# Pre-permuted Q and zero-padded K in a dilated-attention decoder block

## The chip, the cores and the metric

One Trainium2 chip (trn2), all 8 of its cores. Each core computes one element of the batch of 8 and runs the same program on its own data. The metric is device time in microseconds of the slowest core.

## The reference

A decoder block on x of shape (8, 2048, 1024) in float32. After an RMS norm, one matrix w_in gives u, v (gated branch), q, k, v_b (attention) and two gates. The part that the change touches is the attention: 16 heads of 64, each evaluated under three dilated causal windows, whose outputs are mixed by their softmax denominators.

```python
DILATED_PATTERNS = ((128, 1), (512, 4), (2048, 16))
def dilated_window_attention(q, k, v, slopes, window, dilation):
    # query t attends t - j*dilation, j = 0..window//dilation
    ...
    scores = einsum(qs, kb)                # within each residue class of the dilation
    bias = -slopes * (dilation * delta)
    scores = where(valid, scores + bias, -inf)
    p = exp(scores - m); den = sum(p)
    out = einsum(p, vb) / den
    return out, m + log(den)
q = q * 64 ** -0.5
y_b = sum over patterns of softmax(lse)[pattern] * out[pattern]
merged = sigmoid(g_a + b0) * (y_a @ w_a_proj) + sigmoid(g_b + b1) * (y_b @ w_b_proj)
x = x + rms_norm(merged @ w_out)
x = x + rms_norm(square(relu(rms_norm(x) @ w_ff1)) @ w_ff2)
```

Every pattern sees at most 128 keys back in its own dilated order, so scores come in blocks of 128 keys by 128 or 256 queries. The mixture by softmax denominators is the sum of the three unnormalised outputs over the sum of the three denominators; the kernel computes that.

## The kernel before

The program is written out by hand in order of issue. A small scheduler (`Sched`) keeps a list of instructions per engine, and puts in front of each the semaphore waits that its named buffers demand; each engine runs its list in order. DMAs are issued from SP or POOL (a DMA that converts float32 to bfloat16 is issued from POOL), and a DMA waits as any instruction does, in its queue's order. A DMA that writes a named buffer waits also for the landing of the last DMA that wrote the same name.

The block runs in stages: norm and transposes of x to hT (channels by 2048 tokens), the gated branch, the attention, the gates and projections, the output projection, and the MLP in four windows of 512 tokens. The attention stage works on one head pair after the other (loop hp = 0 to 7, buffers d = hp % 2). Within a loop:

- 40 score jobs (`emit_s`), 20 for each head hh of the pair: 8 of pattern 0 (dilation 1), 8 of pattern 1 (dilation 4), 4 of pattern 2 (dilation 16). A job fills one PSUM bank: two matmuls of 256 queries (every second job of pattern 1, and one of pattern 0, has 256 and 128), or in pattern 2 four of 128. ACT takes the exponential to Et (2 buffers), DVE multiplies by the bias table EBh into PT (7 buffers).
- Three jobs later the product with V (`emit_pv`): V carries a column of ones, so that row 64 of the result is the denominator. ACT copies (pattern 0) or DVE adds (patterns 1 and 2, lines 550 and 554) the result into acc, in token order.
- After the last product of a head: the denominators go out to HBM, come back as 16 rows (`norm`, SP), ACT inverts them by logarithm and exponential (lines 563 and 564) and they go back (`norm2`), and two loads broadcast them to 64 rows for a DVE product (`fin`). These run some 1, 5, 10 and 13 jobs later, for head 1 in the next loop.
- Beside every second job one item of preparation for the next pair hp+1 (`prep_items`): the load of bias table and weights; four projections of V, four of K, six groups of V transposes (line 444), four projections of Q. The weights wqkv are three DMAs on POOL (line 410) into the buffer of the next pair's parity; all three write the same name.
- At every tenth job one copy step (`conv`): an MLP weight block is loaded as bfloat16 into stg (2 buffers, POOL) and stored to HBM (SP); 32 steps in all.

The score matmul takes K as stationary operand and Q as moving operand, over 128 partitions that hold both heads. Q is stored twice, once per head, with the other head's 64 partitions zero (QZ): ACT evicts each Q projection in two halves of 64 partitions with the scale 0.125 (line 423), and K in one piece (line 427). For patterns 1 and 2 both operands are read in place with a step of 4 or 16 tokens:

```python
if p == 1:
    c, n = kb // 4, kb % 4
    s = 512 * n + c
    return T[:, s:s + 4 * (128 * nblk - 1) + 1:4]
return T[:, kb:SEQ:16]
```

All matmuls but the transposes stand at line 213 in the profile (the helper `mm`), so rows are told apart by their tiles.

## Time and profile before

| | us |
|---|---|
| median of 2 runs (1595.76 and 1750.71) | 1673.24 |
| the profiled execution | 1594.16 |
| its span on the slowest core (core 6) | 1592.6 |
| spans of the 8 cores | 1576.3 to 1592.6 |

The profile is of one execution, on its slowest core. A busy share is the part of the span in which an engine works; matmul records have modelled ends, so that they overlap: the distance from one start to the next says more than the length. A group of instructions is named out<-moving,stationary for a matmul and out<-in for the rest. PEclk is the TensorE clock that was granted, as a share of 2.4 GHz. Idle time of an engine is put down to what ended it.

### The profile page before, as it was taken

To read this page: it belongs to the slowest core of one execution; us is meant where nothing else is said; L and a number is where in the kernel's file an instruction comes from. 1 tells how busy PE (TensorE), PEld (TensorE's weight loads), DVE (VectorE), ACT (ScalarE), POOL (GpSimd) and SP (SyncE) were. 2 spreads that over 40 slices of the span, in tenths; PEclk is the share of its full clock that TensorE was granted. 3 is DMA by queue.
4 is the path that set the end of the run, shared out by engine and by line. 5 is a ranking of instruction groups with operands and counts; after the bars stand their busy time and mean duration, and the time that the engine had idled before them with its cause. 6 is when DMAs were issued, how large, how long until landed. Compare 5 with 4: busy or idle time off the path is not lost.

```text
span 1592.6 us, 23073 instructions; the slowest of 8 cores (1576.3 to 1592.6 us)
## 1 busy us (share of the span) xinstructions
PE 1343.9 (84%) x7092; PEld 689.8 (43%) x7092; DVE 656.9 (41%) x1136; ACT 696.3 (44%) x1351; POOL 119.9 (8%) x175
## 2 busy tenths in 40 slices
PE   1597836988988978987299999869999999999994
PEld 1233323545555545554144444324444444444442
DVE  3574560455755655666222332333205404502402
ACT  3323203666666666565055555444314414413302
POOL 1110001001000001000111110000000000000000
PEclk9999978989989989987599999879999999999997
DMA  8830017245556446433574442224344553533531
GB/s 176 163 37 1 0 24 113 24 114 102 106 110 107 117 87 119 118 82 101 95 92 45 41 40 27 93 66 158 116 150 164 180 185 124 194 133 146 199 133 79
DMA packets 116376, 165.71 MB, mean 104 GB/s; under 512 B 79616, under 2 KB 90768, under 8 KB 108048
## 3 DMA queue, kind: packets, MB, share of 16 engines
q0 software_dynamic: 96960, 104.88, 32.1%
q1 hardware_dynamic: 19296, 59.36, 11.5%
q8 instruction: 60, 0.98, 0.3%
q14 instruction: 60, 0.49, 0.1%
HBM read 174.44 MB, written 25.43 MB: 125 GB/s over the span
## 4 chain that ended last, share of the span: by engine, by line
PE 66%; DMA 12%; DVE 11%; issue 5%; ACT 4%; DVEq 0%; ACTq 0%; SPq 0%; POOL 0%; POOLq 0%
PE pst L213 64%; DMA sb_denbc<-den_scr 3%; DMA sb_xt<-x 2%; DVE sb_acc L554 2%; DMA sb_dsm<-den_scr 2%; DVE sb_bst L307 1%; DVE sb_big L310 1%; DVE sb_tmpm L340 1%; DMA den_scr<-sb_acc 1%; DVE sb_t L696 1%; DMA sb_wqkv<-w_in 1%; DVE sb_acc L550 1%; DMA sb_wg<-w_in 1%; PE pst L743 1%; ACT sb_gv L304 1%
## 5 line engine op out<-in xcount | busy, mean ns | idle before, releaser
L213 PE MATMUL pst<-sb_h2T,sb_big 128*128 128x512 bf16 x1024 | 228.6, 382 | 2.6 <-ACT sb_h2T L734 1.3
L213 PE MATMUL pst<-sb_hT,sb_w2b 128*128 128x512 bf16 x1024 | 223.9, 379 | 3.0 <-DVE sb_hT L775 1.5
L213 PE MATMUL pst<-sb_QZ,sb_KT 128*128 128x256 bf16 (+1 forms) x768 | 195.5, 365 | 31.8 <-ACT sb_Et L515 30.2
L213 PE MATMUL pst<-sb_hT,sb_wqkv 128*128 128x512 bf16 x768 | 201.7, 412 | 20.4 <-DMA sb_wqkv<-w_in 20.0
L515 ACT ACTIVATE sb_Et<-pst 128x512 bf16<-128x512 f32 x320 | 177.1, 566 | 88.0 <-PE pst L213 42.7
L213 PEld LDWEIGHTS pst<-sb_h2T,sb_big 128*128 128x128 bf16 x1024 | 100.4, 98 | 124.1 <-issue 8.6
L213 PEld LDWEIGHTS pst<-sb_hT,sb_w2b 128*128 128x128 bf16 x1024 | 99.4, 98 | 121.9 <-issue 4.8
L775 DVE TENSOR_TENSOR sb_hT<-sb_hT 128x512 bf16<-128x512 bf16 x128 | 50.2, 421 | 226.3 <-ACT sb_hT L773 226.0
L213 PE MATMUL pst<-sb_hT,sb_wg 128*128 128x512 bf16 x512 | 117.9, 384 | 28.0 <-DMA sb_wg<-w_b 28.0
L213 PE MATMUL pst<-sb_PT,sb_vaug 128*65 128x128 bf16 (+1 forms) x816 | 111.5, 260 | 35.2 <-DVE sb_acc L554 9.3
L525 DVE TENSOR_TENSOR sb_PT<-sb_Et,sb_EBh 128x512 bf16<-128x512 bf16 x176 | 73.4, 425 | 153.5 <-ACT sb_Et L515 151.5
L213 PEld LDWEIGHTS pst<-sb_hT,sb_wqkv 128*128 128x128 bf16 x768 | 81.5, 107 | 114.5 <-issue 46.1
L213 PEld LDWEIGHTS pst<-sb_PT,sb_vaug 128*65 128x65 bf16 x816 | 83.0, 123 | 74.3 <-issue 49.9
L213 PEld LDWEIGHTS pst<-sb_QZ,sb_KT 128*128 128x128 bf16 x768 | 83.0, 125 | 74.3 <-issue 44.3
L773 ACT ACTIVATE sb_hT<-pst 128x512 bf16<-128x512 f32 x128 | 72.9, 595 | 85.4 <-PE pst L213 85.2
L789 ACT ACTIVATE sb_yaT<-pst 128x512 f32<-128x512 f32 x32 | 19.1, 597 | 181.9 <-PE pst L213 181.9
L650 ACT ACTIVATE sb_sg<-pst,sb_bg 128x512 f32<-128x512 f32 x64 | 43.4, 678 | 110.4 <-PE pst L213 110.4
L213 PEld LDWEIGHTS pst<-sb_hT,sb_wg 128*128 128x128 bf16 x512 | 50.6, 99 | 90.0 <-issue 31.0
L657 DVE TENSOR_TENSOR sb_tA<-pst,sb_sg 128x512 f32<-128x512 f32 x32 | 22.1, 692 | 132.3 <-ACT sb_sg L653 116.9
L550 DVE TENSOR_TENSOR sb_acc<-pst,sb_acc 65x512 f32<-65x512 f32 x64 | 69.4, 1085 | 0.1
L554 DVE TENSOR_TENSOR sb_acc<-pst,sb_acc 65x512 f32<-65x512 f32 x64 | 67.3, 1051 | 2.9 <-PE pst L213 0.5
L213 PE MATMUL pst<-sb_hT,sb_wua 128*128 128x512 bf16 x256 | 58.9, 385 | 5.0 <-ACT sb_yaT L360 5.0
(100 smaller groups left out, 1478.3 us busy)
## 6 DMA issues: line engine op xcount, KB each, us to landing
sb_big<-w_bf POOLq DMA_DIRECT2D x32, 1024.0 KB, 6.5
sb_w2b<-w_bf POOLq DMA_DIRECT2D x32, 1024.0 KB, 6.2
sb_stg<-w POOLq DMA_DIRECT2D x32, 512.0 KB, 5.5
w_bf<-sb_stg SPq DMA_DIRECT2D x32, 512.0 KB, 3.9
sb_xt<-x SPq DMA_DIRECT2D x16, 512.0 KB, 7.0
sb_denbc<-den_scr SPq DMA_DIRECT2D x32, 256.0 KB
sb_xo<-x SPq DMA_DIRECT2D x16, 512.0 KB, 4.2
out<-sb_xo SPq DMA_DIRECT2D x16, 512.0 KB, 2.9
```

Of the source, the lines that this page charges most:

```text
L213: S.op("pe", lambda e: e.matmul(out, lhsT=lhsT, rhs=rhs, start=start, stop=stop, skip_group_check=True), reads=reads, writes=writes, signa ...
L304: S.op("act", lambda e, hf=hf, pk=pk: e.activation(out=gv[:, 512 * hf:512 * hf + 512], in_=ps[pk + hf][:, :], func=AF.Gelu_apprx_tanh), re ...
L307: S.op("dve", lambda e, hf=hf: e.bn_stats(out=bst[:, 6 * hf:6 * hf + 6], in_=gv[:, 512 * hf:512 * hf + 512]), reads=[f"gv{hf}"], writes=[" ...
L515: S.op("act", lambda e: e.activation(out=Et[es][:, 0:W], in_=ps[bank][:, 0:W], func=AF.Exp), reads=[], writes=[PK[bank], f"Et{es}"])
L525: S.op("dve", lambda e: e.tensor_tensor(out=PT[ptb][:, :].rearrange("p (a q) -> p a q", q=256), in0=Et[es][:, :].rearrange("p (a q) -> p a ...
L550: S.op("dve", lambda e: e.tensor_tensor(out=av, in0=ps[bank][0:65, :].rearrange("p (n i) -> p n i", n=4), in1=av, op=ALU.add), reads=[], w ...
L554: S.op("dve", lambda e: e.tensor_tensor(out=av, in0=ps[bank][0:65, :].rearrange("p (r i) -> p r i", r=4), in1=av, op=ALU.add), reads=[], w ...
L650: S.op("act", lambda e, j=j, cb=cb, po=po: e.activation(out=sg[j][:], in_=ps[po + j][:, :], func=AF.Exp, scale=-1.0, bias=bg[:, 8 * j + cb ...
L657: S.op("dve", lambda e, po=po: e.tensor_tensor(out=tA[:], in0=ps[po + 2][:, :], in1=sg[0][:], op=ALU.mult), reads=["sg0"], writes=[PK[po + ...
L773: S.op("act", lambda e, fb=fb, pk=pk: e.activation(out=hid[:, fb, :], in_=ps[pk][:, :], func=AF.Relu), reads=[], writes=[PK[pk], f"hid{fb}"])
L775: S.op("dve", lambda e, fb=fb: e.tensor_tensor(out=hid[:, fb, :], in0=hid[:, fb, :], in1=hid[:, fb, :], op=ALU.mult), reads=[], writes=[f" ...
L789: S.op("act", lambda e, cb=cb, pk=pk: e.activation(out=fT[:, cb, :], in_=ps[pk][:, :], func=AF.Copy), reads=[], writes=[PK[pk], f"fT{cb}"])
```

## The change

Q is kept once for both heads (Qn, scaled) and copied at the start of each loop into two further buffers in the order of patterns 1 and 2 (QP1 by DVE, QP2 by ACT), so that the moving operand is contiguous in every pattern. The zero halves are now in K (KZ, one per head), so the K projection is evicted in two halves and the Q projection in one piece. K, the stationary operand, is still read with steps of 4 and 16. The weights of the projections have one buffer (wqkv1) instead of two, with the load of pair hp+2 as the last item of loop hp, and the copy steps of the MLP weights are half as large and twice as many.

```diff
@@ -187,25 +187,26 @@
 
     cvn = [0]
 
-    def conv_w1(fq, h):
+    def conv_w1(fq, q):
         def f(stg):
             b = cvn[0] % 2
             cvn[0] += 1
-            S.dma("pool", lambda e: e.dma_start(out=stg[b][:].rearrange("p (k c) -> p k c", k=4),
-                                                in_=w1_d[:, 4 * h:4 * h + 4, 512 * fq:512 * fq + 512]), f"stgl{b}", writes=[f"stg{b}"])
-            S.dma("sp", lambda e: e.dma_start(out=w1s_d[fq][:, 2048 * h:2048 * h + 2048], in_=stg[b][:]), f"stgs{b}",
+            S.dma("pool", lambda e: e.dma_start(out=stg[b][:].rearrange("p (k c) -> p k c", k=2),
+                                                in_=w1_d[:, 2 * q:2 * q + 2, 512 * fq:512 * fq + 512]), f"stgl{b}", writes=[f"stg{b}"])
+            S.dma("sp", lambda e: e.dma_start(out=w1s_d[fq][:, 1024 * q:1024 * q + 1024], in_=stg[b][:]), f"stgs{b}",
                   reads=[f"stg{b}"], writes=["w1s"])
         return f
 
-    def conv_w2(cb, h2):
+    def conv_w2(cb, q):
         def f(stg):
             b = cvn[0] % 2
             cvn[0] += 1
-            S.dma("pool", lambda e: e.dma_start(out=stg[b][:], in_=w2_d[2 * cb + h2]), f"stgl{b}", writes=[f"stg{b}"])
-            S.dma("sp", lambda e: e.dma_start(out=w2s_d[cb][:, 2048 * h2:2048 * h2 + 2048], in_=stg[b][:]), f"stgs{b}",
+            S.dma("pool", lambda e: e.dma_start(out=stg[b][:], in_=w2_d[2 * cb + q // 2][:, 1024 * (q % 2):1024 * (q % 2) + 1024]),
+                  f"stgl{b}", writes=[f"stg{b}"])
+            S.dma("sp", lambda e: e.dma_start(out=w2s_d[cb][:, 1024 * q:1024 * q + 1024], in_=stg[b][:]), f"stgs{b}",
                   reads=[f"stg{b}"], writes=["w2s"])
         return f
-    conv = [conv_w1(fq, h) for fq in range(8) for h in range(2)] + [conv_w2(cb, h2) for cb in range(8) for h2 in range(2)]
+    conv = [conv_w1(fq, q) for fq in range(8) for q in range(4)] + [conv_w2(cb, q) for cb in range(8) for q in range(4)]
     S.dma("sp", lambda e: e.dma_start(out=ident[:], in_=ident_d[:, :]), "c0a", writes=["ident"])
     S.dma("sp", lambda e: e.dma_start(out=identf[:], in_=identf_d[:, :]), "c0b", writes=["identf"])
 
@@ -371,15 +372,16 @@
     YA = [f"ya{c}_{w}" for c in range(8) for w in range(4)]
     with ExitStack() as ph:
         EBh = [sb(ph, f"EBh{i}", [128, 10, 128], BF16) for i in range(2)]
-        QZ = [[sb(ph, f"QZ{i}_{hh}", [128, SEQ], BF16) for hh in range(2)] for i in range(2)]
-        KT = [sb(ph, f"KT{i}", [128, SEQ], BF16) for i in range(2)]
+        Qn = [sb(ph, f"Qn{i}", [128, SEQ], BF16) for i in range(2)]
+        QP = [sb(ph, f"QP{p}", [128, SEQ], BF16) for p in (1, 2)]
+        KZ = [[sb(ph, f"KZ{i}_{hh}", [128, SEQ], BF16) for hh in range(2)] for i in range(2)]
         VT = sb(ph, "VT", [128, SEQ], BF16)
         vaug = [sb(ph, f"vaug{i}", [128, 48, 2, 65], BF16) for i in range(2)]
         NET, NPT, LAG = 2, 7, 3
-        stg = [sb(ph, f"stg{i}", [128, 2048], BF16) for i in range(2)]
+        stg = [sb(ph, f"stg{i}", [128, 1024], BF16) for i in range(2)]
         Et = [sb(ph, f"Et{i}", [128, 512], BF16) for i in range(NET)]
         PT = [sb(ph, f"PT{i}", [128, 512], BF16) for i in range(NPT)]
-        wqkv = [sb(ph, f"wqkv{i}", [128, 8, 384], BF16) for i in range(2)]
+        wqkv1 = sb(ph, "wqkv", [128, 8, 384], BF16)
         norm_base = nc.sbuf_base
         accs = [sb(ph, f"acc{i}", [128, SEQ], F32) for i in range(2)]
         denbc = sb(ph, "denbc", [64, 1024], F32)
@@ -388,13 +390,7 @@
         SB_, AB_ = [2, 3, 4], [5, 6, 7]
 
         def tokapN(T, p, kb, nblk):
-            if p == 0:
-                return T[:, 128 * kb:128 * kb + 128 * nblk]
-            if p == 1:
-                c, n = kb // 4, kb % 4
-                s = 512 * n + c
-                return T[:, s:s + 4 * (128 * nblk - 1) + 1:4]
-            return T[:, kb:SEQ:16]
+            return T[:, 128 * kb:128 * kb + 128 * nblk]
 
         sctr = [0]
         actr = [0]
@@ -406,9 +402,6 @@
 
             def load():
                 S.dma("sp", lambda e: e.dma_start(out=EBh[d][:], in_=eb_d[:, 10 * hp:10 * hp + 10, :]), f"ebh{d}", writes=[f"EBh{d}"])
-                for j in range(3):
-                    S.dma("pool", lambda e, j=j: e.dma_start(out=wqkv[d][:, :, 128 * j:128 * j + 128], in_=wblk(win_d, 16 + 8 * j + hp)),
-                          f"wqkv{d}", writes=[f"wqkv{d}"])
             items.append(load)
 
             def proj(j, w):
@@ -416,16 +409,16 @@
                     pk = pctr[0] % 2
                     pctr[0] += 1
                     for kc in range(8):
-                        mm(ps[pk][:, :], wqkv[d][:, kc, 128 * j:128 * j + 128], hT[:, kc, 512 * w:512 * w + 512], kc == 0, kc == 7,
-                           [f"wqkv{d}"] + HT[4 * w:4 * w + 4], [PK[pk]], kc == 7)
+                        mm(ps[pk][:, :], wqkv1[:, kc, 128 * j:128 * j + 128], hT[:, kc, 512 * w:512 * w + 512], kc == 0, kc == 7,
+                           ["wqkv"] + HT[4 * w:4 * w + 4], [PK[pk]], kc == 7)
                     if j == 0:
+                        S.op("act", lambda e: e.activation(out=Qn[d][:, 512 * w:512 * w + 512], in_=ps[pk][:, :], func=AF.Copy,
+                                                           scale=0.125), reads=[], writes=[PK[pk], f"Qn{d}"])
+                    elif j == 1:
                         for hh in range(2):
                             S.op("act", lambda e, hh=hh: e.activation(
-                                out=QZ[d][hh][64 * hh:64 * hh + 64, 512 * w:512 * w + 512], in_=ps[pk][64 * hh:64 * hh + 64, :],
-                                func=AF.Copy, scale=0.125), reads=[], writes=[PK[pk], f"QZ{d}_{hh}"])
-                    elif j == 1:
-                        S.op("act", lambda e: e.activation(out=KT[d][:, 512 * w:512 * w + 512], in_=ps[pk][:, :], func=AF.Copy),
-                             reads=[], writes=[PK[pk], f"KT{d}"])
+                                out=KZ[d][hh][64 * hh:64 * hh + 64, 512 * w:512 * w + 512], in_=ps[pk][64 * hh:64 * hh + 64, :],
+                                func=AF.Copy), reads=[], writes=[PK[pk], f"KZ{d}_{hh}"])
                     else:
                         S.op("act", lambda e: e.activation(out=VT[:, 512 * w:512 * w + 512], in_=ps[pk][:, :], func=AF.Copy),
                              reads=[], writes=[PK[pk], "VT"])
@@ -459,18 +452,33 @@
             while deferred and (force or deferred[0][0] <= gs[0]):
                 deferred.pop(0)[1]()
 
+        def load_w(hp):
+            for j in range(3):
+                S.dma("pool", lambda e, j=j: e.dma_start(out=wqkv1[:, :, 128 * j:128 * j + 128], in_=wblk(win_d, 16 + 8 * j + hp)),
+                      "wqkv", writes=["wqkv"])
+
         its0 = prep_items(0)
+        load_w(0)
         its0[0]()
         for i in range(2):
             S.op("dve", lambda e, i=i: e.memset(vaug[i][:].rearrange("p a b c -> p (a b) c")[:, :, 64:65], 1.0),
                  reads=[], writes=[f"vaug{i}"])
-            S.op("dve", lambda e, i=i: e.memset(QZ[i][0][64:128, :], 0.0), reads=[], writes=[f"QZ{i}_0"])
-            S.op("dve", lambda e, i=i: e.memset(QZ[i][1][0:64, :], 0.0), reads=[], writes=[f"QZ{i}_1"])
+            S.op("dve", lambda e, i=i: e.memset(KZ[i][0][64:128, :], 0.0), reads=[], writes=[f"KZ{i}_0"])
+            S.op("dve", lambda e, i=i: e.memset(KZ[i][1][0:64, :], 0.0), reads=[], writes=[f"KZ{i}_1"])
         for it in its0[1:]:
             it()
+        load_w(1)
         for hp in range(8):
             d = hp % 2
             nxt = prep_items(hp + 1) if hp < 7 else []
+            if hp < 6:
+                nxt.append(lambda hp=hp: load_w(hp + 2))
+            S.op("dve", lambda e, d=d: e.tensor_copy(out=QP[0][:, :].rearrange("p (c j) -> p c j", c=4),
+                                                     in_=Qn[d][:, :].rearrange("p (j c) -> p c j", c=4)),
+                 reads=[f"Qn{d}"], writes=["QP1"])
+            S.op("act", lambda e, d=d: e.activation(out=QP[1][:, :].rearrange("p (r i) -> p r i", r=16),
+                                                    in_=Qn[d][:, :].rearrange("p (i r) -> p r i", r=16), func=AF.Copy),
+                 reads=[f"Qn{d}"], writes=["QP2"])
             sjobs, pvjobs = [], []
             for hh in range(2):
                 eb0 = 5 * hh
@@ -509,8 +517,9 @@
                 cw = 256 if p < 2 else 128
                 nk = len(sj["kbs"])
                 for i, (kb, nblk) in enumerate(sj["kbs"]):
-                    mm(ps[bank][:, cw * i:cw * i + 128 * nblk], tokap(KT[d], slice(0, 128), p, kb), tokapN(QZ[d][hh], p, kb, nblk),
-                       i == 0, True, [f"KT{d}", f"QZ{d}_{hh}"], [PK[bank]], i == nk - 1)
+                    qsrc, qk = (Qn[d], f"Qn{d}") if p == 0 else (QP[p - 1], f"QP{p}")
+                    mm(ps[bank][:, cw * i:cw * i + 128 * nblk], tokap(KZ[d][hh], slice(0, 128), p, kb), tokapN(qsrc, p, kb, nblk),
+                       i == 0, True, [f"KZ{d}_{hh}", qk], [PK[bank]], i == nk - 1)
                 W = cw * (nk - 1) + 128 * sj["kbs"][-1][1]
                 S.op("act", lambda e: e.activation(out=Et[es][:, 0:W], in_=ps[bank][:, 0:W], func=AF.Exp),
                      reads=[], writes=[PK[bank], f"Et{es}"])
@@ -597,7 +606,7 @@
                 if si % 2 == 1 and ni < len(nxt):
                     nxt[ni]()
                     ni += 1
-                if si % 10 == 5 and conv:
+                if si % 5 == 2 and conv:
                     conv.pop(0)(stg)
             while ptr < len(pvjobs):
                 emit_pv(pvjobs[ptr])
```

## Rows read from the trace of the kernel before

**Rows 1.** The page: busy us, share, instructions by engine
```profile
PE 1343.9 (84%) x7092; PEld 689.8 (43%) x7092; DVE 656.9 (41%) x1136; ACT 696.3 (44%) x1351; POOL 119.9 (8%) x175
```

**Rows 2.** The page: the chain that ended last, by engine
```profile
PE 66%; DMA 12%; DVE 11%; issue 5%; ACT 4%; DVEq 0%; ACTq 0%; SPq 0%; POOL 0%; POOLq 0%
```

**Rows 3.** Stages of loop 2: us, busy PE PEld DVE ACT POOL, PEclk, DMA share, GB/s
```profile
404.10:429.40 25.30, 25.20 (x139) 14.66 (x138) 15.32 (x31) 15.21 (x31) 0.74 (x1) 0.94 0.45 111
429.40:446.20 16.80, 11.86 (x120) 8.81 (x119) 9.14 (x18) 12.84 (x22) 3.78 (x5) 0.96 0.66 97
446.20:460.20 14.00, 14.00 (x63) 7.54 (x62) 8.52 (x18) 9.49 (x18) 0.35 (x1) 0.81 0.69 132
460.20:467.60 7.40, 5.41 (x37) 3.62 (x36) 5.91 (x9) 3.46 (x6) 0.74 (x1) 0.84 0.49 73
```

**Rows 4.** PE in order of time: start us, us, instruction; patterns 0, 1, 2
```profile
408.40 0.38 PE L213 MATMUL pst<-sb_QZ,sb_KT 128*128 128x256 bf16 x2
408.62 0.55 PE L213 MATMUL pst<-sb_PT,sb_vaug 128*65 128x256 bf16 x4
...
422.34 0.62 PE L213 MATMUL pst<-sb_QZ,sb_KT 128*128 128x256 bf16 x2
422.79 0.56 PE L213 MATMUL pst<-sb_PT,sb_vaug 128*65 128x256 bf16 x4
...
425.26 1.11 PE L213 MATMUL pst<-sb_QZ,sb_KT 128*128 128x128 bf16 x4
426.19 0.57 PE L213 MATMUL pst<-sb_PT,sb_vaug 128*65 128x256 bf16 x4
```

**Rows 5.** Groups of PE by shape: count, busy us, mean ns; V transposes
```profile
L444 PE MATMUL pst<-sb_ident,sb_VT 128*128 128x128 bf16 x384 | 30.3, 222 | 2.2 <-ACT sb_vaug L448 1.7 <-ACT sb_KT L427 0.4
```

**Rows 6.** Groups of ACT and DVE by shape
```profile
L423 ACT ACTIVATE sb_QZ<-pst 64x512 bf16<-64x512 f32 x64 | 37.8, 591 | 26.7 <-PE pst L213 23.1 <-ACT sb_QZ L423 0.4
...
L448 ACT ACTIVATE sb_vaug<-pst 128x1024 bf16<-128x1024 bf16 x48 | 48.9, 1020 | 0.5
...
L267 DVE COPY sb_hT<-pst 128x1024 bf16<-128x1024 bf16 x16 | 10.9, 683 | 0.7 <-PE pst L264 0.7
```

**Rows 7.** POOL in order of time, and the weight loads to landing
```profile
278.57 0.88 POOL L410 DMA_DIRECT2D sb_wqkv<-w_in  x1 [5.09 <-PE pst L213]
288.47 0.88 POOL L410 DMA_DIRECT2D sb_wqkv<-w_in  x1 [4.17 <-DMA sb_wqkv<-w_in]
...
444.53 0.87 POOL L410 DMA_DIRECT2D sb_wqkv<-w_in  x1 [5.01 <-DMA sb_wqkv<-w_in]
...
DMA to landing us min/median/max: 4.2/5.4/6.4
```

**Rows 8.** The chain in order of time: the first weight loads
```profile
231.20 6.36 DMA sb_wqkv<-w_in
238.08 4.23 DMA sb_wqkv<-w_in
243.19 4.45 DMA sb_wqkv<-w_in
```

**Rows 9.** Windows from first V to first Q projection, loops 0, 1, 5, 6
```profile
281.80:321.90 40.10, 35.90 (x248) 22.55 (x246) 19.61 (x43) 26.91 (x50) 2.50 (x3) 0.97 0.20 30
343.10:385.00 41.90, 36.03 (x249) 22.64 (x247) 23.05 (x46) 27.35 (x52) 4.87 (x6) 0.95 0.57 110
...
592.10:633.30 41.20, 36.08 (x248) 22.64 (x247) 23.07 (x46) 27.40 (x52) 3.72 (x5) 0.96 0.56 105
654.10:694.00 39.90, 35.78 (x247) 22.57 (x246) 22.79 (x46) 27.21 (x52) 1.59 (x3) 0.97 0.36 96
```

**Rows 10.** The page: loads of MLP weights: KB each, us to landing
```profile
sb_stg<-w POOLq DMA_DIRECT2D x32, 512.0 KB, 5.5
```

**Rows 11.** Busy us behind two waits for weights; PEclk is the granted clock
```profile
247.80:253.60 5.80, 5.80 (x14) 2.00 (x15) 0.00 (x0) 0.60 (x1) 0.87 (x1) 0.50 0.63 62
...
791.90:796.30 4.40, 4.34 (x11) 1.61 (x12) 0.00 (x0) 0.67 (x1) 0.87 (x1) 0.50 0.92 151
```

## The prediction

> **What bounds the kernel now.** Read the page first: of the span of 1592.6 us (the table above) TensorE is busy 84% [rows 1], and two thirds of the chain that ended last is TensorE's own work [rows 2]. That is an average over stages. The change lies in the attention stage, about 232 to 768 us, eight loops of one head pair each, so I read next the busy times by stage of one loop [rows 3]. The reader is to see four parts. In the first (25.3 us: the V and K projections of the next pair, with the jobs of head 0) PE is busy 25.2 us. In the second (16.8 us: transposes of V, first jobs of head 1) PE has 11.9 us and ACT 12.8. In the third (14.0 us: Q projections) PE is busy throughout, at a mean clock of 0.81. The fourth is the 7.4 us from the last Q projection to the next loop's first V projection, where DVE is busiest with 5.9 us. So PE time taken out of the first and third parts shortens a loop; out of the other two, little.
>
> Then the single matmuls of the score jobs [rows 4], by the distance from a job's start to that of the next instruction. Pattern 0 reads Q contiguously: two matmuls of 256 columns in 0.22 us (408.40 to 408.62). Pattern 1 reads every 4th column: the same shapes take 0.45 us. Pattern 2 reads every 16th: four matmuls of 128 columns, again 512 in all, take 0.93 us.
>
> **The change part by part.** *Contiguous Q.* Per pattern 1 job 0.45 - 0.22 = 0.23 us goes for 512 columns, 0.17 for the short jobs of 384 (three quarters of it); per pattern 2 job 0.93 - 0.22 = 0.71. K stays strided as the stationary operand; the 384 V transposes, two thirds of them with a strided stationary operand, occupy PE for 30.3 us, 0.08 us each [rows 5], so the stride costs on the moving side. A head has 4 long and 4 short jobs of pattern 1 (1.6 us) and 4 of pattern 2 (2.8 us); a pair 8.8 us, of which the path sees: in the first part eight pattern 1 and two pattern 2 jobs, 1.6 + 1.4 = 3.0; the other two pattern 2 jobs open the second part, 1.4 at most, and I count 0.9, as ACT and DVE take over there; the four pattern 1 jobs that follow count nothing; in the third part four pattern 1 jobs, two of them at half clock (0.4), and two of pattern 2 (1.4): 1.8. The last two jobs fall into the fourth part, which a new wait covers (below). So 5.7 us a loop, 40 us over the seven loops that project. Bounds: 4.4 to 8.8 a loop.
>
> The Trainium skill has a rule against half of this: SBUF — State Buffer, section "Door 1: The DMA port swizzle", says in its remark on cachelines that reads at full bandwidth need two hits per 16-byte line, so bf16 may be strided by 8 elements for free. By it pattern 1, at 4 elements, loses nothing today, and the sum would come out 14 us higher (2.0 us a loop). The trace disagrees: 0.45 against 0.22 us [rows 4]; the measurement decides.
>
> *Zeros in K instead of Q.* Q's eight half-height evictions of 0.59 us [rows 6] become four whole ones, K's four whole ones eight halves; by the halves' price that is four more, 2.4 us of ACT work, in the first part, 15.2 + 2.4 = 17.6 us, against PE's 25.3 - 3.0 = 22.3. PE still leads; nothing is paid. If ACT did lead now and then, up to 1 us a loop.
>
> *Two copies at the head of each loop.* 128x2048, strided reads: no such row. ACT takes 1.02 us for 128x1024, DVE's copy 0.68 [rows 6], so 2.0 and 1.4 us, up to 1.5 times that for the stride. They are issued ahead of the loop's first exponentials and products, and PE would wait behind those. In loops 0 to 6 the new wait below covers them. In loop 7 nothing does; there the faster jobs gain about as much. I count zero, between -3 and +4 us.
>
> *One weight buffer instead of two.* This decides. Today the three loads of a pair's weights go into the other buffer a loop ahead; one is issued at 444.53, in the middle of loop 2, long before its use [rows 7]. After, loads for pair hp+2 may start only when PE has finished the last Q projection of pair hp+1, near the loop's end, and PE needs all three for the V projection in the 4th job of the next loop: today 7.4 us later [rows 3]. The three run one after another: POOL waits for each to land before it issues the next, 4 us at a time [rows 7], because all write one tile. At the start of the stage PE waits for just such a triple: 6.36, 4.23, 4.45 and the issues between, 231.20 to the first matmul near 247.8: 16.6 us [rows 8]. With half a microsecond (my estimate) from PE's end to POOL's issue that is 17.1, of which 7.4 are covered: 9.7 us of new idle time per loop, six times, 58 us. In loop 0 the loads can start where POOL issues one today, at 278.57; that triple's third is issued at 288.47 and lands after the least time, 4.2 to 4.3: near 292.8 [rows 7], against 281.8, where the projections start now [rows 9]: 11 us. Together 69 us. Bounds of a triple: 14.2 us (this one) and 3 x 6.4 + 2 x 0.55 = 20.3 (the slowest landing); by the median landing of 5.4 it is 17.3. I take the 16.6, as there too little else is in flight.
>
> Behind that waiting matmul in PE's queue stands everything; ACT and DVE run dry. In POOL's queue the loop's copies of the MLP weights stand behind the loads; the store of the first of these stands on SP ahead of the store of the inverted sums and the loads of the denominators for head 1. The first copy is issued some 12.5 us after the first load and lands 5.5 us later [rows 10], at about 18; the denominators follow at about 23 to 25; DVE wants them in job 9, about 9 us after PE resumes, at 26. It just fits: 0, at worst 2 us a loop.
>
> *The clock.* After waits of this kind the granted clock stayed at 0.50 (1.2 GHz) for 5.8 us of projections, and for 4.4 us in a later stage [rows 11]; half of that is lost, 2.2 to 2.9 us. Today's loop start pays about 0.5 (its clock is 0.84 [rows 3]). Net 2.0 a loop, 14 us over seven; bounds 0 and 20.
>
> *What leaves the middle of the loop.* The triples now load during the second part of loops 1 to 5. From first V to first Q projection those five took from 41.9 (loop 1) to 41.2 us (loop 5), mean 41.1; loops 0 and 6, without a triple there, 40.1 and 39.9 [rows 9]. So 1.1 us a loop, 5.5 us, come back.
>
> *Halved copies of the MLP weights.* 64 instead of 32, same bytes, on POOL and SP; POOL is busy 8% of the span [rows 1]. Nothing on the path.
>
> **Sum.** Against the profiled execution's 1594.2 us (span 1592.6): + 69 + 14 - 40 - 5.5 = +37.5, so 1632 us. The runs shown took 1595.76 and 1750.71; the profiled execution stands beside the lower one, and their median lies between two executions and is not used. About 2% is what a measurement of this kernel can tell from no change: faster is below 1562, slower above 1626.
>
> **Rivals.**
> 1. *The loads cost their quiet price.* Triples of 14.2 (-2.4 us x 6 = -14), a warm clock after 2.5 us (-5), both pattern 2 jobs of the second part felt in full (-3.5) give 1609: within 2%. For it: the 14.2 us triple ran inside this stage. Against: eight cores load at once, and the other triples took longer.
> 2. *More is lost.* Triples of 17.5 (+5), ACT leads in the K projections (+7), denominators late by 1 us a loop (+7): 1651.
> 3. *Faster: the loads are hidden.* If POOL's three loads overlapped, one landing of 5.4 us and two issues would fit in the 7.4 us; no wait, no cold clock: 1594 - 40 - 5.5 = 1548. The turn comes where wait and clock together fall under 45.5/7 = 6.5 us a loop, a triple of about 11.4 us. No triple is that short, and POOL's rows show the waits between them.
> 4. *The change doesn't do what it says:* the time sits in K's strided weight loads. Then the 40 us stay, and it is 1672. Rows 5 speak against it.
>
> **How the numbers follow.** Forecast case (1618 to 1645) 0.42, rival 1 (1593 to 1618) 0.28, rival 2 0.18, rival 3 0.08, rival 4 0.04. The range runs from 1592, the lower end of rival 1, to 1662, past rival 2's 1651, and leaves out rivals 3 and 4 and some of the tails. Slower by over 2%: three quarters of the forecast case, rivals 2 and 4 and rounding: 0.52. Within 2%: 0.40. Faster: 0.08.
>
> **What would show it.** In the profile after: seven waits of PE for the weight loads, 9 to 11 us each, where today there is one of 20; POOL waiting between the loads at loop starts; the clock at 0.50 just behind each; score matmuls of patterns 1 and 2 at the distance of pattern 0's, job for job 0.22 us; the first part, without its wait, about 20 to 22 us; the middle of loops 1 to 5 near 40 us less what the jobs gain. I am wrong if PE does not wait for the weights, if the waits are under 5 us, or if strided jobs keep their distances.

## The result, and the profile after

The changed kernel takes 1649.19 us (median of 11 runs), the kernel before 1595.5 us (median of 10 runs beside them): a ratio of 1.032 with a 95% interval of 1.028 to 1.036, so some 51 us slower. The ratio leaves out runs in which one die ran at a lower clock; the 1673 us that stand ahead of the prediction contain one. The profiled execution took 1645.45 us, with a span of 1643.9 us on core 4, against 1594.2 and 1592.6. The forecast of 1632 us, 37.5 us slower, had the direction and the wait that causes it, and was 14 us short.

From the page of the kernel after, the busy time of the engines, the chain by engine, and the loads of the MLP weights:

```profile
PE 1293.9 (79%) x6971; PEld 666.0 (41%) x7092; DVE 665.5 (40%) x1144; ACT 723.8 (44%) x1359; POOL 139.3 (8%) x207
...
PE 60%; DMA 17%; DVE 10%; issue 7%; ACT 5%; DVEq 0%; SPq 0%; ACTq 0%; POOL 0%; POOLq 0%
...
sb_stg<-w POOLq DMA_DIRECT2D x64, 256.0 KB, 4.9
```

Against [rows 1], PE has 50.0 us less to do, and the span is 51.3 us longer. (The trace lacks 121 matmul records of this core, as x6971 against x7092 shows; the six cores that have them all in both traces come to the same 50 us in the mean.) Against [rows 2], the chain has 6 points less of PE and 5 more of DMA. The change made PE's work shorter, as it says, and put 101 us of idle time beside it, 65 of them the new waits for weights below.

Loop 2 by stage, to be held against [rows 3] and, in the next two lines, loops 0 and 1 from first V to first Q projection against [rows 9]; the last line is the start of loop 2 once more, by itself, against [rows 11] (columns as there):

```profile
435.50:458.80 23.30, 21.77 (x128) 13.00 (x132) 9.58 (x22) 14.74 (x30) 1.41 (x2) 0.90 0.46 104
458.80:476.20 17.40, 10.38 (x118) 7.86 (x117) 10.51 (x20) 13.62 (x24) 2.11 (x3) 0.94 0.44 83
476.20:488.20 12.00, 11.73 (x64) 6.82 (x65) 7.22 (x16) 7.60 (x15) 0.71 (x1) 0.80 0.48 126
488.20:505.60 17.40, 3.65 (x35) 2.34 (x33) 10.56 (x16) 7.76 (x8) 4.05 (x5) 0.69 0.64 79
...
297.50:335.70 38.20, 32.74 (x243) 21.11 (x247) 18.02 (x39) 27.91 (x51) 3.52 (x5) 0.90 0.43 82
367.30:405.80 38.50, 32.12 (x243) 20.76 (x247) 20.10 (x41) 28.27 (x53) 3.52 (x5) 0.94 0.49 99
...
435.50:440.00 4.50, 4.26 (x13) 2.12 (x15) 0.00 (x0) 0.81 (x2) 0.39 (x1) 0.50 0.53 121
```

The third part is 2 us shorter. The first is not: [rows 3] counts it from 404.10, but the first V projection of that loop loads its weights 1.9 us later,

```profile
405.96 0.36 PEld L213 LDWEIGHTS pst<-sb_hT,sb_wqkv 128*128 128x128 bf16 x2
```

and from there it is 23.4 us, against 23.3 now. The fourth has grown from 7.4 to 17.4 us, with PE busy for 3.65 of them. Loop 2 itself starts behind such a wait, with the granted clock at 0.50, 1.2 GHz (last line). In the first part PE is no longer busy throughout: 21.77 of 23.30 us.

POOL in order of time at the end of that loop, and PE's waits for the weights in the whole span (us in total, times, longest us); the answer to [rows 7] and [rows 8]:

```profile
488.69 0.88 POOL L457 DMA_DIRECT2D sb_wqkv<-w_in  x1 [10.10 <-PE pst L214]
493.69 0.88 POOL L457 DMA_DIRECT2D sb_wqkv<-w_in  x1 [4.12 <-DMA sb_wqkv<-w_in]
500.26 0.88 POOL L457 DMA_DIRECT2D sb_wqkv<-w_in  x1 [5.69 <-DMA sb_wqkv<-w_in]
...
PE pst L214 <- DMA sb_wqkv<-w_in: 85.7, 8, 20.3
```

The first load waits for PE's last Q projection, each later one for the one before, and PE resumes at 505.60, 17 us after the first issue. Of eight waits one, 20.3 us, is the start of the stage, which stood there before; the other seven come to 65.4 us, 9.3 each.

PE in order of time, a job of pattern 0, one of pattern 1 and one of pattern 2, each with the next instruction, against [rows 4]:

```profile
442.01 0.38 PE L214 MATMUL pst<-sb_Qn,sb_KZ 128*128 128x256 bf16 x2
442.23 0.60 PE L214 MATMUL pst<-sb_PT,sb_vaug 128*65 128x128 bf16 x5
...
444.56 0.38 PE L214 MATMUL pst<-sb_QP,sb_KZ 128*128 128x256 bf16 x2
444.77 0.60 PE L214 MATMUL pst<-sb_PT,sb_vaug 128*65 128x128 bf16 x5
...
454.64 0.41 PE L214 MATMUL pst<-sb_QP,sb_KZ 128*128 128x128 bf16 x4
454.89 0.38 PE L214 MATMUL pst<-sb_PT,sb_vaug 128*65 128x256 bf16 x2
```

Pattern 1 went from 0.45 to 0.21 us, pattern 2 from 0.93 to 0.25, beside 0.22 for pattern 0. K, still strided as stationary operand, can cost no more than the last 0.03; pattern 2 also has four matmuls in a job instead of two.

ACT's groups by shape, the evictions of K in halves and Q in one piece, and the copy to the order of pattern 2, against [rows 6]; then DVE's copy (count, least/median/largest ns):

```profile
L419 ACT ACTIVATE sb_KZ<-pst 64x512 bf16<-64x512 f32 x64 | 37.7, 590 | 12.5 <-PE pst L214 9.5
...
L479 ACT ACTIVATE sb_QP<-sb_Qn 128x2048 bf16<-128x2048 bf16 x8 | 32.1, 4016 | 0.1
...
L415 ACT ACTIVATE sb_Qn<-pst 128x512 bf16<-128x512 f32 x32 | 19.1, 597 | 30.2 <-PE pst L214 29.8
...
L476 DVE COPY sb_QP<-sb_Qn x8: 1194/1204/1595, 283.7 to 768.5; 128x2048 bf16<-128x2048 bf16 x8
```

### The profile page after: what moved, and what is told of

Its sections match the earlier page's. It is cut to its first block, busy times and chain, and to the rows that moved or that the text cites. A ratio compares the mean times of both kernels' runs of the same rounds, so it can differ in the third digit from the quotient of the medians.

```text
span 1643.9 us, 23177 instructions; the slowest of 8 cores (1624.8 to 1643.9 us)
## 1 busy us (share of the span) xinstructions
PE 1293.9 (79%) x6971; PEld 666.0 (41%) x7092; DVE 665.5 (40%) x1144; ACT 723.8 (44%) x1359; POOL 139.3 (8%) x207
## 4 chain that ended last, share of the span: by engine, by line
PE 60%; DMA 17%; DVE 10%; issue 7%; ACT 5%; DVEq 0%; SPq 0%; ACTq 0%; POOL 0%; POOLq 0%
PE pst L214 58%; DMA sb_wqkv<-w_in 8%; DMA sb_denbc<-den_scr 2%; DMA sb_xt<-x 2%; DMA sb_dsm<-den_scr 2%; DVE sb_acc L563 2%; DVE sb_bst L308 1%; DVE sb_big L311 1%; DVE sb_tmpm L341 1%; DMA den_scr<-sb_dsm 1%; DVE sb_t L705 1%; DMA den_scr<-sb_acc 1%; PE pst L752 1%; ACT sb_Et L524 1%; ACT sb_vaug L441 1%
## 5 line engine op out<-in xcount | busy, mean ns | idle before, releaser
L214 PEld LDWEIGHTS pst<-sb_PT,sb_vaug 128*65 128x65 bf16 x816 | 75.2, 118 | 91.2 <-issue 88.4
L214 PE MATMUL pst<-sb_QP,sb_KZ 128*128 128x128 bf16 (+1 forms) x512 | 75.7, 254 | 28.0 <-ACT sb_Et L524 27.2
L423 ACT ACTIVATE sb_VT<-pst 128x512 bf16<-128x512 f32 x32 | 19.1, 597 | 124.8 <-PE pst L214 124.8
L214 PE MATMUL pst<-sb_hT,sb_wua 128*128 128x512 bf16 x250 | 66.7, 426 | 5.5 <-ACT sb_yaT L361 5.0
L559 DVE TENSOR_TENSOR sb_acc<-pst,sb_acc 65x512 f32<-65x512 f32 x64 | 69.7, 1089 | 0.1
L214 PEld LDWEIGHTS pst<-sb_QP,sb_KZ 128*128 128x128 bf16 x512 | 48.7, 133 | 50.4 <-issue 36.1
```

What stands on the lines that cost most here:

```text
L214: S.op("pe", lambda e: e.matmul(out, lhsT=lhsT, rhs=rhs, start=start, stop=stop, skip_group_check=True), reads=reads, writes=writes, signa ...
L423: S.op("act", lambda e: e.activation(out=VT[:, 512 * w:512 * w + 512], in_=ps[pk][:, :], func=AF.Copy), reads=[], writes=[PK[pk], "VT"])
L559: S.op("dve", lambda e: e.tensor_tensor(out=av, in0=ps[bank][0:65, :].rearrange("p (n i) -> p n i", n=4), in1=av, op=ALU.add), reads=[], w ...
```

## The experiments

For each run I took the four parts from the projections in the trace, from the first weight load to the end of the last matmul: means over the eight cores, of seven loops (six for the fourth part), in us. All ratios are to the kernel before, run beside.

| run | ratio, 95% interval | first | second | third | fourth |
|---|---|---|---|---|---|
| before | 1 | 24.0 | 16.3 | 13.5 | 7.3 |
| after | 1.032, 1.028 to 1.036 | 23.2 | 15.9 | 11.1 | 17.1 |
| e2 one buffer only | 1.041, 1.037 to 1.044 | 25.0 | 15.5 | 12.7 | 17.1 |
| e7 half steps only | 1.013, 1.003 to 1.022 | 25.2 | 16.1 | 13.1 | 8.9 |
| e8 zeros in K only | none | 24.0 | 16.2 | 13.6 | 7.3 |
| e3 after, strided Q | 1.049, 1.046 to 1.051 | 24.9 | 16.2 | 13.1 | 17.0 |
| e4 after, copies once | 1.031, 1.028 to 1.035 | 23.2 | 15.7 | 10.9 | 17.2 |
| e9 after, whole steps | 1.025, 1.022 to 1.028 | 22.5 | 15.7 | 10.9 | 17.2 |
| e1 early loads | 1.011, 1.006 to 1.016 | 25.5 | 18.3 | 11.5 | 8.0 |
| e5 e1, late stores | 1.000, 0.998 to 1.001 | 25.0 | 16.0 | 10.9 | 8.8 |
| e6 after, late stores | 1.038, 1.034 to 1.041 | 22.4 | 15.4 | 10.5 | 18.2 |
| e10 early loads, whole | 0.996, 0.994 to 0.998 | 25.6 | 15.9 | 10.9 | 8.3 |
| e11 e10, DVE copies | 0.995, 0.993 to 0.997 | 26.4 | 15.9 | 10.8 | 8.2 |
| e12 e10, strided Q | 0.999, 0.996 to 1.002 | 25.9 | 16.2 | 13.1 | 6.7 |
| e13 loads in mid-loop | 0.982, 0.979 to 0.984 | 23.2 | 15.9 | 11.0 | 8.6 |
| e14 e13, late denominators | 0.979, 0.976 to 0.982 | 21.5 | 15.6 | 12.3 | 8.4 |
| e15 before, late denominators | 0.994, 0.991 to 0.996 | 23.9 | 13.7 | 12.4 | 10.6 |
| e16 e13, strided Q | 0.992, 0.989 to 0.995 | 25.8 | 16.0 | 13.0 | 6.7 |

**The wait alone.** e2 is the kernel before with a single weight buffer:

```diff
-                        mm(ps[pk][:, :], wqkv[d][:, kc, 128 * j:128 * j + 128], ...
+                        mm(ps[pk][:, :], wqkv1[:, kc, 128 * j:128 * j + 128], ...
+            if hp < 6:
+                nxt.append(lambda hp=hp: load_w(hp + 2))
```

> The kernel before with one change: a single weight buffer, its loads issued as the last item of a loop, as in the changed kernel; strided Q, zeros in Q and full copy steps stay. Theory: the wait and the clock come in full, 70 + 14, less up to 5 us for the loads that leave the middle of the loop: 1595 + 80 = 1675 us. Rival: strided matmuls and the den round trips left slack that takes up half of it: 1635 us.

Measured: 1658.7 us, some 64 us more, between the two. Loop 2 by stage on its slowest core (columns as above):

```profile
436.00:460.80 24.80, 24.78 (x128) 13.98 (x129) 11.52 (x24) 13.48 (x27) 1.48 (x2) 0.92 0.58 131
460.80:476.40 15.60, 11.74 (x118) 8.80 (x117) 8.90 (x17) 12.79 (x22) 0.01 (x1) 1.00 0.32 70
476.40:489.60 13.20, 13.20 (x63) 7.31 (x62) 8.15 (x18) 9.47 (x18) 0.00 (x0) 0.87 0.27 81
489.60:507.90 18.30, 5.38 (x36) 3.25 (x34) 8.66 (x13) 4.55 (x8) 4.14 (x5) 0.64 0.65 77
```

The fourth part grows as in the changed kernel. The second and third shrink by 0.8 and 0.9 us in the mean: with the triple gone from the loop's middle the DMA share there is 0.32 and 0.27, against 0.66 and 0.69 in [rows 3]. That the loads themselves held PE up is not shown, for the third part at least: PE is busy throughout in both kernels, and what differs is the granted clock, 0.86 in the mean before and 0.93 in e2. The first part grows by 1.0 us, the colder clock behind the wait: over its first 4.5 us the granted clock is 0.55 in the mean, against 0.76 before.

**The contiguous Q with the wait in place.** e3 is the changed kernel with Q read by strides from Qn and no copies; e4 makes the copies in loop 0 alone.

```diff
-                    qsrc, qk = (Qn[d], f"Qn{d}") if p == 0 else (QP[p - 1], f"QP{p}")
+                    qsrc, qk = Qn[d], f"Qn{d}"
```

> The changed kernel with Q read in place with steps of 4 and 16 and without the two copies at the head of the loop; all else as changed. Theory: 5.7 us a loop come back on PE in seven loops (+40), loop 7 loses its copies (-5): 1649 + 35 = 1684 us. Rival: the contiguous reading was worth little, since ACT, DVE and the round trips of the denominators held the loops: 1655 us or less.

> The changed kernel with the two copies of Q made in loop 0 alone: later loops read the order of loop 0's Q for patterns 1 and 2, so that part of the scores is that of another pair. This measures what the copies cost. Theory: in loops 0 to 6 the wait for weights covers them, only loop 7 shows them: 1649 - 5 = 1644 us. Rival: they delay each loop by their 4 us on ACT: 1649 - 30 = 1619 us.

Measured: e3 1670.27 us, 1.6% above the changed kernel, so contiguous Q and copies together are worth 26 us there. e4 took 1641.67 us, a ratio within 0.1% of the changed kernel's: under the wait the copies cost nothing that can be measured.

**The edits costed at nothing.** e7 is the kernel before with 64 half copy steps, e8 the kernel before with the zeros in K and Q kept once, strided. e9 is the changed kernel with 32 whole steps (to find the room, the denominators' tile is 32x64 instead of 16x128):

```diff
-                if si % 5 == 2 and conv:
+                if si % 10 == 5 and conv:
```

> The kernel before with one change: the copies of the MLP weights in 64 half steps. Theory: the 11 us by which strided Q in the changed kernel was slower than the kernel before with one buffer come from here (64 DMAs more on POOL and SP, SP held before loads): 1594 + 8 = 1602 us. Rival: nothing, as forecast: 1594 us, and the 11 us come from the zeros in K.

> The kernel before with one change: zeros in K instead of Q, Q kept once and read in place with steps. ACT evicts K in halves during the first part and Q in one piece in the third. Theory: PE leads both parts, so nothing moves: 1594 us, within 0.5%. Rival: ACT holds the K projections back by 1 us a loop: 1602 us.

> The changed kernel with the MLP weights copied in 32 whole steps, as before (the inverted sums lie in 32 rows of 64 instead of 16 of 128, to make room). Theory: the half steps hold SP before loads that have not landed; alone they cost 1.3%, here part of that lies under the wait for weights: a ratio of 1.024 to the kernel before, 1630 us, and SP waits for such loads a few times instead of 20. Rival: in the changed kernel they cost nothing, 1.032.

Measured: e8's lowest run took 1592.65 us (no ratio is on record) and its parts are those of before: zeros in K cost nothing that shows. e9 took 1631.58 us, 0.76% or 12 us below the changed kernel. e7 says the same with a wide interval, 0.3 to 2.2%. SP's waits for the load of a copy step (us in total, times, longest us), in the kernel before, the changed kernel, e7 and e9, in this order:

```profile
SPq L99 <- DMA sb_stg<-w: 34.0, 2, 32.4
```

```profile
SPq L99 <- DMA sb_stg<-w: 159.9, 20, 65.6
```

```profile
SPq L99 <- DMA sb_stg<-w: 85.0, 16, 30.3
```

```profile
SPq L99 <- DMA sb_stg<-w: 67.6, 2, 64.7
```

Two waits became 16 to 20. SP serves the denominators' round trip too, in order: a store that waits for its load holds back what stands behind it. For the denominators of head 1, which fall into the first part, the load that broadcasts them leaves SP 3.2 us after ACT's inversion in the changed kernel and 1.6 in e9, and DVE stands 2.4 and 0.6 us a loop for them (means over cores and loops). Of e9's 12 us, 4 lie behind the last Q projection (888.3 us to the program's end after the change, 884.7 in e9, 883.3 before), 5 in the first parts. What the denominators' other tile does by itself was not run; e7, which keeps the old tile, points the same way.

**The wait taken away.** e1 gives the weights of V, K and Q a name each and loads each third right behind the last projection that reads it:

```diff
-                           ["wqkv"] + HT[4 * w:4 * w + 4], [PK[pk]], kc == 7)
+                           [f"wqkv{j}"] + HT[4 * w:4 * w + 4], [PK[pk]], kc == 7)
+                    if w == 3 and hp < 7:
+                        load_w(hp + 1, j)
```

> The changed kernel, but each third of the single weight buffer (V, K, Q columns) has its own name and is reloaded for the next pair as soon as its last projection of this pair is issued, so that V's load has most of a loop. Theory (the late load is what costs): the seven waits of 9 to 11 us (70 us) and the half clock behind them (14 us) go, 1649 - 84 = 1565 us, and PE stands at about 7 us between the last Q and the next V projection. Rival A: the copies at the head of each loop, 4.0 us on ACT, were hidden by the wait and now cost as in loop 7, about 4 us in each of seven loops: 1593 us. Rival B: the wait was not the cause of the loss but filled up with work that was late anyway: above 1620 us.

Measured: 1607.45 us, and none of the theories has it. PE waits once for weights in the whole span, but SP now stands for copy steps:

```profile
SPq L99 <- DMA sb_stg<-w: 223.0, 30, 46.4
```

The loads wait on POOL for PE, the copy steps' loads stand behind them, their stores stand on SP, and the denominators behind those: the second part is 2 us longer. So e5 issues each store one step later, and e6 does so in the changed kernel:

> The kernel of the first experiment (loads of the weights split and early) with one more edit: the store of each copy step of the MLP weights is issued on SP one step later, when its load has landed. Theory: in the first experiment SP stood 223 us (30 times) before loads of MLP weights that POOL could no longer issue ahead, and the denominators' DMAs stood behind; with the stores late, the first part falls from 25.4 to about 22 us and the second from 18.3 to about 16: 5 us a loop in seven loops and a few in the last, 1607 - 38 = 1570 us. Rival: the two parts were held by the copies of Q on ACT and DVE and by ACT and DVE work that PE no longer hides: 1600 us or more.

> The changed kernel with the stores of the copy steps one step later and nothing else. Theory: SP's waits before loads of MLP weights (160 us, 20 times, against 34 us, twice, before) go; most lie under the wait for weights, so that only the first and second part and loop 7 gain, 1 us a loop and 3 in the last: a ratio to the kernel before of 1.026, 1636 us. Rival: the stores were what held loop 7 and the second part, 15 us or more: 1628 us or less. Or nothing moves: 1645 us.

Measured: e5 1590.87 us, 17 less than e1 but short of what was hoped. e6 1649.27 us, no gain: its first three parts are 0.5 to 0.8 us shorter each, and the fourth 1.1 longer, a wait that takes back what stands ahead of it. Nor did the late stores take SP's waits away, as the theory had it; in e6:

```profile
SPq L99 <- DMA sb_stg<-w: 121.2, 18, 65.9
```

Behind the last Q projection e6 needs 892.5 us, 4 more than the changed kernel. So e6 doesn't test what those waits cost; that rests on e9 and e7. e10 is e1 with whole steps, e11 puts both copies on DVE, e12 reads Q by strides.

> Weights reloaded early by thirds (as in the first experiment) and whole copy steps: what is left of the change is contiguous Q, its copies and the zeros in K. Theory: the waits for weights and SP's waits are gone, the contiguous reads give 3 us in the first and 2 in the third part, the copies cost 1.5 at the loop's head and 5 in loop 7: 1591 - 7 x 3.5 + 5 = 1571 us. Rival: PE's gain ends at DVE and the denominators anyway (in the fifth run the first part took 25 us without strides), and the copies of Q take the rest: 1590 us.

> As the run before, with both copies of Q on DVE; ACT's copy took 4.0 us, DVE's 1.2. Theory: ACT's 4.0 us stand ahead of the first exponentials of each loop and PE waits for these; DVE takes 1.2 to 2 us for it: 1 to 2 us less a loop, 1560 us, or 10 us under the run before. Rival: DVE, which leads at the loop's end, passes its longer queue on to PE: no better than the run before.

> As the run before last (early loads, whole steps) with Q read in place with steps and no copies: the difference is what contiguous Q is worth when no wait for weights covers anything. Theory: 5.7 us a loop as forecast, less the copies' 1.5 and 5 in loop 7: 25 us more than with contiguous Q, 1595 us, the time of the kernel before. Rival: less than 10 us between the two.

Measured: 1586.55, 1589.65 and 1588.48 us. The engine of the copies makes no difference, and between e10 and e12 the contiguous Q is worth 0.3%, 5 us, by ratios whose intervals overlap: it is not told apart from nothing. It still saves 2.2 us in the third part; 1.6 go back in the fourth, where no wait covers the copies any more, and the first part is hardly shorter. Why, e10's first parts show by loop (0, 1, 3, 6; columns as above):

```profile
274.60:296.90 22.30, 22.30 (x134) 13.31 (x133) 9.53 (x25) 15.85 (x31) 1.65 (x2) 0.89 0.40 76
330.70:356.10 25.40, 22.11 (x129) 12.63 (x128) 13.42 (x29) 16.00 (x33) 1.63 (x2) 0.90 0.51 119
...
453.20:481.80 28.60, 23.29 (x133) 13.36 (x132) 14.47 (x30) 16.09 (x33) 1.65 (x2) 0.87 0.47 106
...
642.10:665.40 23.30, 21.32 (x134) 12.66 (x132) 12.89 (x28) 15.85 (x33) 0.53 (x1) 0.94 0.55 135
```

PE's own work is 21 to 23 us in each, but loops 1 to 5 are up to 6 us longer. Two things meet there alone: loads of the next weights and denominators of the pair before. Loop 0 has the loads and no such denominators, loop 6 the denominators and no loads, and both take 22 to 23 us. In loop 3 of e10, in order of time, a load of weights and the second load of the denominators:

```profile
465.29 0.89 POOL L399 DMA_DIRECT2D sb_wqkv<-w_in  x1 [18.71 <-PE pst L213]
...
466.82 0.53 SPq L578 DMA_DIRECT2D sb_denbc<-den_scr  x1
...
476.15 1.22 DVE L585 TENSOR_TENSOR sb_ytmp<-sb_acc,sb_denbc 64x1024 bf16<-64x1024 f32 x1 [5.26 <-DMA sb_denbc<-den_scr]
...
478.04 0.50 PE L213 MATMUL pst<-sb_PT,sb_vaug 128*65 128x256 bf16 x2 [5.31 <-DVE sb_PT L538]
```

The denominators arrive 9.3 us after their issue; DVE stands 5.26 us for them, and PE 5.31 for DVE. From issue to use this load takes 7.6 to 8.2 us in loops 1 to 5 (means over the cores) and 4.6 in loop 6. e13 moves the loads to the 37th and 39th job of a loop, behind its last copy step; e14 also reads the denominators 2 to 3 jobs later, and e15 does that alone, in the kernel before. e16 is e13 with the strided Q.

```diff
-                    if w == 3 and hp < 7:
-                        load_w(hp + 1, j)
+                if si == 36 and hp < 6:
+                    load_w(hp + 2, 2)
+                    load_w(hp + 2, 1)
+                if si == 38 and hp < 6:
+                    load_w(hp + 2, 0)
```

> Edit: the kernel of e10 (three weight buffers by thirds, whole copy steps), but the loads of the V and K weights of the next loop but one are issued on POOL at the 37th job of the loop and those of the Q weights at the 39th, instead of right behind the last projection that reads them. Theory, that in loops 1 to 5 the early loads collide with the round trip of the denominators of the second pair of heads (first part 25 to 29 us there against 22 in loop 0 without early loads): the first part falls to about 22.5 us in every loop, six times some 2.5 us are gained, 1572 us, ratio 0.986. Rival, that the first part is long there for the denominators' own latency: first part stays at 25 to 28 us and the time within 4 us of 1586, ratio 0.995.

> Edit: the kernel of e13 with the denominators read later: the second step of normalisation 7 jobs behind the first instead of 5, the last steps 13 and 16 jobs behind instead of 10 and 13. Theory, that the contiguous Q's gain is lost in DVE's wait for the denominators' DMA, with everything queued behind it: the wait of DVE for that tile falls from some 42 us to under 15, first part about 21.5 us, 1562 us, ratio 0.980. Rival, that this wait hides behind other work: the wait falls and the time stays within 5 us of e13.

> Edit: the kernel before with only the later denominators of e14. Control for e14. Theory, that the wait for the denominators costs only where Q's scores are short: within 5 us of the kernel before, ratio 0.997 to 1.003. Rival, that it costs in both kernels alike: as many us gained here as from e13 to e14, some 8 to 10 us, ratio 0.994.

> Edit: the kernel of e13 with Q read by strides as before the change (no copies, Q's scores as the kernel before has them); e13 ran at 0.982 of the kernel before with the contiguous Q. Theory, that the early loads' collision hid the contiguous Q's gain between e10 and e12: here the strided Q costs most of the forecast's 5.7 us in each of 7 loops, first part 25 against 23.2 and third part 13.3 against 11, 1595 us, ratio 0.998. Rival, that the contiguous Q is worth only some 5 us wherever no wait for weights stands behind it: 1575 us, ratio 0.985.

Measured: e13 1569.99 us, 1.8% faster than the kernel before, as its theory had it. The same pair of instructions in its loop 3, and its first parts of loops 1 and 3:

```profile
468.96 0.53 SPq L578 DMA_DIRECT2D sb_denbc<-den_scr  x1
472.68 1.22 DVE L585 TENSOR_TENSOR sb_ytmp<-sb_acc,sb_denbc 64x1024 bf16<-64x1024 f32 x1 [0.51 <-DMA sb_denbc<-den_scr]
...
336.30:358.80 22.50, 21.74 (x133) 12.73 (x132) 13.03 (x28) 15.64 (x33) 0.74 (x1) 0.92 0.50 126
...
453.60:476.90 23.30, 22.76 (x132) 13.24 (x131) 12.83 (x27) 15.85 (x33) 0.74 (x1) 0.88 0.62 139
```

3.7 us from issue to use instead of 9.3, and 4.5 to 5.0 in the mean of the cores, loop by loop. e14 took 1566.42 us, a ratio whose interval overlaps e13's, and DVE's wait did not fall (29.8 us in e13, 33.8 in e14): its theory fell, though the first part came to the 21.5 us it named; the third grew by 1.3. e15 took 1590.17 us, 0.65% below the kernel before: its theory, no gain, fell too, and its rival's 0.994 came. There PE idles 1.9 us in the second part instead of 4.5, and in the third, behind it, the granted clock is 1.00 in the mean instead of 0.86. e16 took 1583.14 us: 1.0%, or 16 us, above e13, between the theory's 25 and the rival's 5. e16's first part is 25.8 us, longer than the 24.0 of before with the same strided Q, so not all of the 16 us is Q's. ACT's waits for the denominators, in e13 and e16:

```profile
ACT sb_dsm L570 <- DMA sb_dsm<-den_scr: 24.6, 11, 9.7
```

```profile
ACT sb_dsm L570 <- DMA sb_dsm<-den_scr: 42.3, 16, 8.8
```

In the first parts of loops 1 to 6 ACT stands 2.6 us for them in e16, 0.7 in e13 and 0.4 before (means over the cores): 1.9 us a loop, about what e16's first part is too long by. As an estimate from these, some 4 or 5 of the 16 us are left for Q and its copies; no run separates them.

Against the kernel before, e1, e5 and e10 to e14 and e16 have one gain that has nothing to do with Q: the first V projection of the stage waits for one load instead of three, and starts 8 to 12 us earlier (246.1 us before, 237.8 in e13, 235.5 in e16). Some 8 of e13's 29 us are that.

## Why the prediction was right or wrong

Two steps of the prediction failed by what they cost. "Nothing on the path" for the halved copies put a term at nothing by POOL's busy share, and it measured +12 us (point 7). The -40 us for the contiguous Q counted 0.9 us a loop in the second part that never reached the path, and the whole term measured -25 us (point 4). The waits for weights, which decide the direction, came as worked out.

The total splits by runs that differ in one part: one buffer +64 us (before to e2), contiguous Q with zeros in K and copies -25 (e2 to e9, 1.041 to 1.025), half steps +12 (e9 to after); these add up to the +51 by the way they are taken. The forecast had +77.5, -40 and 0.

1. *Waits for weights, +69: right.* The fourth part grew by 9.8 us against 9.7 in the working, loop 0's by 12.1 (3.5 to 15.6) against 11: six times 9.8 and 12.1 are 71. The triples ran one landing after another, as it said: from POOL's first issue to PE's next projection 16.6 us in the mean of cores and loops, the figure that the working took. Rivals 1 and 3 fall here.
2. *Half clock behind them, 2.0 us a loop: mis-sized.* Behind the wait the clock was at 0.50 for 4.5 us in loop 2, as in [rows 11], but not in every loop (mean 0.55 in e2, 0.57 after), and the start of a loop before was colder than the 0.5 us that was taken off for it (mean 0.76 over 4.5 us, which is 1.1). The first part of e2 grew by 1.0 us: 7 us over the loops, not 14.
3. *Triples leave the middle, 1.1 us a loop: mis-sized.* e2's second and third parts shrank by 0.8 and 0.9. The working looked only as far as the first Q projection and missed the third part, whose gain is one of the clock. Nor did its rows show that triples cost time there: of the five loops, 2 and 3, which [rows 9] leaves out, took 40.1 and 39.7 us, no more than the two without a triple. It is 12 us for seven loops instead of 5.5, so points 1 to 3 come to +66 by parts, 64 by the ratio, against +77.5.
4. *Contiguous Q, 5.7 us a loop: the mechanism right, the sum too large.* Each job runs at 0.21 to 0.25 us. From e2 to e9 the first part gained 2.5 us (forecast 3.0), the third 1.8 (1.8), the second lost 0.2 where 0.9 was counted: 4.1 a loop, below the stated bound of 4.4. "the other two pattern 2 jobs open the second part, 1.4 at most, and I count 0.9" is the step that failed: nothing of it reached the path. In that part PE's idle time rose from 3.6 to 5.2 us, so the shorter jobs only made PE wait longer. With the 0.2 lost that is 1.1 us a loop, 8 of the 15 us; the first part's 0.5 a loop makes 3 or 4 more, and the rest lies outside the three parts. The sign "the first part, without its wait, about 20 to 22 us" did not come either, with 23.2 in the mean: the 25.3 of [rows 3] had 1.9 us of the loop before in it. The Trainium skill's remark on cachelines (SBUF — State Buffer, section "Door 1: The DMA port swizzle"), by which a stride of 4 bf16 elements is free, is contradicted once more by pattern 1: 0.45 us strided, 0.21 contiguous.
5. *Zeros in K, nothing: right* (e8). The halves cost 590 ns each, as those of Q in [rows 6].
6. *Copies, 2.0 and 1.4 us, under cover: right in cover, wrong in price.* DVE took 1.20 us, but ACT 4.02, beyond the 3.0 of the upper bound. The wait hid it (e4). Where there is no wait the price shows: e13's fourth part is 1.9 us longer than e16's, and loop 0's 3.4 (6.9 against 3.5).
7. *"Halved copies of the MLP weights. ... Nothing on the path": wrong, 12 us.* The step reckoned with POOL's busy share, but in the first parts what counted was SP's order. Halving the bytes took the landing only from 5.5 [rows 10] to 4.9 us, and SP stands 20 times instead of twice for a load that is not there, ahead of the denominators. On the landing the Trainium skill (SBUF — State Buffer, section "The DMA setup-cost knee") has a fixed cost of about 2 us in each transfer; by its fit, as an estimate, halving saves 0.6 us, and the rows agree in the difference. The 4 us lost behind the last Q projection, where the working counted zero, come of the half steps too: e9 has them back, e4 has not. By which wait they come is not shown. The step on the denominators, "It just fits: 0, at worst 2 us a loop", belongs here; it was worked out with the first copy alone in the queue.

So 1632 fell short by 12 us for half steps that were not counted and 15 of a contiguous Q that was counted too high, less 13 us by which points 2 and 3 were too dear. That it is no further off is in part luck: without those 13 us the miss would be 27. The direction held, for the reason given; the time lies at the upper end of the likeliest case (1645) or just above it. Rival 2's 1651 was nearest by number, by another way than it said.

What stays open is how much the contiguous Q is worth by itself: 25 us where a wait stands behind it, 5, within noise, in e10 against e12, 16 in e13 against e16, of which ACT's waits are a part. Shown is that the third part keeps its 2 us a loop in every pair, and that the fourth is 1.6 to 1.9 longer with the copies when no wait covers them. In the first part of e10 PE idles 2.9 us, in e12's 1.3: there most of the time saved became waiting.

## What to carry to other kernels

A buffer given up to make room for a faster layout is paid for where its load then starts: count the serial landings from the last reader to the next use before counting the saving. Cost a split transfer by what stands behind it in its queue, not by the queue's busy share, and place early loads where no small round trip on the path shares the time; from e10 to e13 that alone took the ratio to the kernel before from 0.996 to 0.982. A layout's gain is worth what its stage's next limit leaves of it, so measure it in the kernel in which it will stay.

## What was not expected of the hardware

ACT took 4.02 us for a 128x2048 copy that reads every 16th bf16 element, where its 128x1024 copies, which read PSUM, take 1.02 [rows 6]: double the price per element. DVE took 1.20 for the copy that reads every 4th, and 1.99 in e11 for the one that reads every 16th. The 256 KB load of the denominators took 9.3 us beside a load of weights and a copy step in e10, and 3.7 in the same loop of e13, where the weights load elsewhere. Strided stationary operands, which the prediction took to be free, show in the matmuls' distance by no more than 0.03 us a job.
